# Turning the memory rows inside the values' blocks, and ScalarE's softmax work ahead of the layer norm's in the last dilated head

### What does this kernel compute?

```python
# first block, layer 0
mem_n = rmsnorm(mem, mem_norm_g)                       # 256 x 1024
h = rmsnorm(x, norm_g[0])
q, k, v, f_logit, q_mem, z = split_cols(h @ fox_w_in, [...])
main = fox_attention(q, k, v, f_logit, b_f)            # 12 heads of 128
memo = mem_cross_attention(q_mem, mem_n, w_kv)         # 4 heads, keys and values from mem_n
x = x + concat(main, memo) * silu(z) @ w_out
# second block
q, k, v, glu_in, gates = split(rms_norm(x) @ w_in)
for g, (window, dilation) in enumerate(((128, 1), (512, 4), (2048, 16))):
    outs[g], m[g], l[g] = dilated_group_attention(q[g], k[g], v[g], bias, window, dilation)
w = l * exp(m - max over groups)
a = sum(w * o) / sum(w)                                # 4 joined heads
c = silu(layer_norm(causal_depthwise_conv(glu(glu_in))))
mixed = g_a * (a @ w_attn_out) + g_c * (c @ conv_pw_w)
out = mixed @ w_out
```

### Which lines change?

At the start, TensorE no longer turns the first four memory chunks inside the gate's block. It turns chunks 0 to 3 after the first value block and chunks 4 to 7 after the second. ScalarE makes the high parts inside the value blocks' turns, and VectorE copies the gate out ahead of all the low parts. TensorE waits for that copy only before it writes the bank that it was in, at the tenth matmul of the value blocks. In the last dilated head ScalarE's layer norm step 7 is moved from before the second exponentials, their store and the copy of the first values to after them, ahead of the load.

```diff
 def value_turns(L):                       # ScalarE
     for b in range(HEADS):
         ...
         split("val" + str(L), 0, b)
+        if L == 0 and b < 2:
+            for c in range(4 * b, 4 * b + 4):
+                mem_high(c)
...
 split("fox", 0, 2)
 act.wait_ge(taken0, 2)
-for c in range(KC):
-    mem_high(c)
 z_and_v("fox", 0, 0)
...
-                    if h == JOINED - 1:
+                    if h == JOINED - 1 and b != 7:
                         layer_norm(b)
...
                     if b == 7:
                         d_exp(h, 1)
                         d_store(h, 1)
                         d_vtok(h, 0)
+                        if h == JOINED - 1:
+                            layer_norm(7)
                         d_load(h, 0)
...
-dve.wait_ge(taken0, 2)                    # VectorE
-for c in range(4):
-    mem_low(c)
 arrived("fox", 0, 2)
 tt(z[0][:], proj[fox.bank(2)][:], rms[:], ALU.mult).then_inc(evac, 1)
-for c in range(4, KC):
+dve.wait_ge(taken0, 2)
+for c in range(KC):
     mem_low(c)
...
-def first_mem(c):                         # TensorE
-    if c == 5:
-        pe.wait_ge(mem_scaled, MT)
-        pe.wait_ge(taken0, 2)
-        pe.wait_ge(rms_ready, 1)
-        pe.wait_ge(b_out, 2)
-        for x in range(4):
-            turn_mem(x)
-products("fox", 0, 2, 2, H, each=first_mem)
+products("fox", 0, 2, 2, H)
...
+                    if L == 0 and (x, j) == (0, NT - 1):
+                        pe.wait_ge(evac, PH["fox"].g(0, 2) + 1)
                     mm(y, Hh[:, x, at], high[:, c, :], start=(x == 0), stop=False)
...
 pe.wait_ge(taken0, 3)
+pe.wait_ge(b_out, 2)
+pe.wait_ge(evac, PH["fox"].g(0, 1) + 1)
 for b in range(HEADS):
-    if b == 0:
-        pe.wait_ge(evac, PH["fox"].g(0, 2) + 1)
...
     values_of(0, b)
     if b == 0:
+        pe.wait_ge(mem_scaled, MT)
+        pe.wait_ge(rms_ready, 1)
+        for x in range(4):
+            turn_mem(x)
+    if b == 1:
         for x in range(4, KC):
             pe.wait_ge(mem_lo, x - 3)
             turn_mem(x)
```

### What did one profiled run look like?

How to read it: one execution, slowest core, us unless ns; L and a number is a source line. 1 busy time by engine, 2 the same in 40 slices (tenths; PEclk the granted TensorE clock), 3 DMA queues, 4 the chain that set the end, 5 groups by cost and what they waited for, 6 DMA issues and landing times.

```text
span 1885.4 us, 23623 instructions
## 1 busy us (share of the span) xinstructions
PE 1850.5 (98%) x8452; PEld 1504.9 (80%) x8452; DVE 838.7 (44%) x1481; ACT 728.0 (39%) x1147; POOL 770.0 (41%) x362
## 2 busy tenths in 40 slices
PE   7999999999999999999999999998999989999998
PEld 6887777888888777888888888867788778888887
DVE  6024334443110454443259989936323364445202
ACT  5333333333233454433343143337232364444323
POOL 3444344443444333444444343313344444444442
PEclk9999999999999999999999999999999999999999
DMA  5333332333333323333333533312333323333332
GB/s 157 115 87 82 92 89 79 96 89 89 100 89 112 90 79 90 89 89 91 99 91 99 108 84 90 79 36 71 90 94 100 96 72 90 100 91 98 112 93 98
DMA packets 293551, 174.22 MB, mean 92 GB/s; under 512 B 16369, under 2 KB 280073, under 8 KB 293473
## 3 DMA queue, kind: packets, MB, share of 16 engines
q1 hardware_dynamic: 280528, 165.17, 30.9%
q0 software_dynamic: 2448, 7.93, 1.7%
q10 hardware_dynamic: 10496, 0.07, 0.3%
HBM read 170.95 MB, written 2.20 MB: 92 GB/s over the span
## 4 chain that ended last, share of the span: by engine, by line
PE 93%; DVE 3%; DMA 2%; ACT 2%; issue 1%; POOL 0%; SPq 0%; DVEq 0%; ACTq 0%; POOLq 0%
PE proj L1808 22%; PE proj L1810 22%; PE proj L1809 22%; PE A L1903 1%; PE PV L1936 1%; PE A L2058 1%; PE A L2060 1%; PE A L2059 1%; PE A L2338 1%; PE A L2337 1%; PE A L2339 1%; DVE A L1491 1%; PE PV L1940 1%; PE A L1909 1%; PE A L1919 1%; PE A L1999 1%
## 5 line engine op out<-in xcount | busy, mean ns | idle before, releaser
L520 POOL TENSOR_TENSOR wlo<-wraw,whi 128x1024 fp32r<-128x1024 f32 (+1 forms) x305 | 724.5, 2378 | 1051.1 <-ACT whi L635 1050.3
L635 ACT ACTIVATE whi<-wraw 128x1024 fp32r<-128x1024 f32 (+1 forms) x304 | 318.4, 1048 | 772.7 <-DMA wraw<-w_in 173.2
L1808 PE MATMUL proj<-Hh,whi 128*128 128x512 f32 x1448 | 584.2, 403 | 0.7 <-DVE uv L1744 0.5
L1810 PE MATMUL proj<-Hh,wlo 128*128 128x512 f32 x1448 | 565.9, 391 | 0.0
L1809 PE MATMUL proj<-Hl,whi 128*128 128x512 f32 x1448 | 565.2, 390 | 0.0
L1808 PEld LDWEIGHTS proj<-Hh,whi 128*128 128x128 f32 x1448 | 272.9, 188 | 62.8 <-issue 5.5
L1809 PEld LDWEIGHTS proj<-Hl,whi 128*128 128x128 f32 x1448 | 272.9, 188 | 60.8 <-issue 6.5
L1810 PEld LDWEIGHTS proj<-Hh,wlo 128*128 128x128 f32 x1448 | 272.4, 188 | 57.8
L1491 DVE SCALAR_TENSOR_TENSOR A<-cin,dwT,A 128x512 f32<-128x512 f32 x232 | 175.1, 755 | 6.8
L1808 PE MATMUL proj<-Oh,whi 128*128 128x512 f32 x256 | 101.0, 394 | 0.0
L1810 PE MATMUL proj<-Oh,wlo 128*128 128x512 f32 x256 | 99.7, 389 | 0.0
(11 more groups left out here) (433 smaller groups left out, 2749.5 us busy)
## 6 DMA issues: line engine op xcount, KB each, us to landing
wraw<-w_in SPq DMA_DIRECT2D x68, 512.0 KB, 3.8
wraw<-fox_w_in SPq DMA_DIRECT2D x57, 512.0 KB, 3.8
wraw<-ret_w_in SPq DMA_DIRECT2D x44, 512.0 KB, 3.8
wraw<-w_up SPq DMA_DIRECT2D x44, 512.0 KB, 3.9
wraw<-w_out SPq DMA_DIRECT2D x40, 512.0 KB, 3.9
wraw<-w_down SPq DMA_DIRECT2D x22, 512.0 KB, 3.6
wraw<-w_mem_kv SPq DMA_DIRECT2D x16, 512.0 KB, 4.0
wraw<-conv_pw_w SPq DMA_DIRECT2D x8, 512.0 KB, 3.9
```

Of the source, the lines that this page charges most:

```text
L520: pool.tensor_tensor(wlo[s][:, 0:r, :], wraw[s][:, 0:r, :], whi[s][:, 0:r, :].bitcast(F32), ALU.subtract).then_inc(w_lo, 1)
L635: f(whi[s][:, 0:r, :], wraw[s][:, 0:r, :], ACT.Copy).then_inc(w_hi, 1)
L1808: mm(dst, whi[s][:, c, :], xh, start=(first and c == 0), stop=False)
L1810: ins = mm(dst, wlo[s][:, c, :], xh, start=False, stop=(last and c == chunks - 1))
```

### How fast was the old version?

| | before |
|---|---|
| median of 3 runs | 1887.58 us (1885.61 to 1887.77) |
| profiled execution, its own time | 1887.11 us |
| its span in the trace | 1885.4 us |
| mean granted TensorE clock | 0.995 |
| PE busy | 1850.5 us (98%) |
| DVE, ACT, POOL busy | 838.7, 728.0, 770.0 us |

### What was predicted before the run?

TensorE, busy for 98% of the span, was taken as the bound, so only its queue's waits counted: 2.7 us at the start plus 0.6 us in the last head, 3.3 us in total, giving 1884.3 us, range 1882.6 to 1886.2.

### Faster or slower?

Change in run time: -0.35%.

| | before | changed |
|---|---|---|
| median | 1887.77 us (7 runs, 1885.61 to 1890.37) | 1881.23 us (7 runs, 1878.49 to 1883.64) |
| ratio, 95% interval | | 0.9965 (0.9953 to 0.9977) |
| profiled execution, its own time | 1887.11 us | 1882.43 us |
| its span in the trace | 1885.4 us | 1880.8 us |
| its mean granted clock | 0.995 | 0.995 |

What follows compares the result with a forecast made beforehand.

Steps and rivals of the forecast that it cites:

- the start gives 2.7 us: At the start, TensorE's 1.7 and 1.4 us waits go and 0.3 us comes: 2.8 us, taken as 2.7 us.
- 0.3 us in the prediction: At the start, the gate's copy ends near 45.3 us, some 0.3 us after TensorE reaches the shared bank.
- most of the 4.9 us wait in the last head would only move: In the last head, values copied 3.8 us earlier, but TensorE then waits about 4 us for the scaled scores.
- the last head gives only 0.6 us: In the last head, the statistics' load and ScalarE's chain through layer norm to the third mix block come 0.6 us earlier.
- ScalarE issues that after both pieces of work: In the last head, the statistics' load follows exponentials and copy (3.1 us) and layer norm (3.8 us): 1295.5 us, before 1296.11.
- a term that the prediction put at nothing: GpSimd's: In the last head, the sum has no GpSimd term; ScalarE's chain from the load onwards moves by 0.6 us.
- its second term: The last head's part of the predicted gain, 0.6 us.

### Why was the prediction right on the start and too small on the last head?

**That the start gives 2.7 us was right.** TensorE waited 1.7 us for the bias rows and 1.4 us for the gate's copy, and both waits are gone. A wait of 0.2 us at the gate's bank came instead, 0.3 us in the prediction. At the last head, 1,200 us later, everything stood 2.66 us earlier, 0.2 us of it from ahead of the changed place. From a VectorE operation ahead of that place to the last value matmul behind it, the new start took 80.8 and 81.0 us in two traces and the old one 83.5 and 83.6 us, with the same granted clocks. With the start changed alone, the kernel took 1884.63 us beside 1887.97 (ratio 0.9984, 0.9975 to 0.9994), and nothing later gave it back.

**That most of the 4.9 us wait in the last head would only move was right.** TensorE's 4.9 us wait was for ScalarE's copy of the values. The copy came 3.8 us earlier, that wait fell to 1.1 us, and 3.0 us stood at the turning of the scaled scores, where the prediction had about 4.

**That the last head gives only 0.6 us was wrong: it gave 1.9 us.** The first step that failed is "ScalarE issues that after both pieces of work", said of the load that brings the row statistics back from DRAM, the two pieces being the softmax's exponentials and copy, and step 7 of the layer norm. The program order says so, but the trace doesn't. ScalarE's work itself ended where the prediction put the load: its next weight rounding started 7.7 us after the one of step 7, and the predicted 1295.5 us is 7.8 us after the one of before. The load went out at 1291.23 us, in the last tanh, ahead of the two `Ch` copies (1291.76 to 1292.90 us) that stand before it. It has a wait of its own for the store alone, which now lay 3.1 us back instead of 1.6 and so no longer held it. The last wait ahead of it in the program that was still to be met is the tanh's, for a product that ended at 1291.19; that this set the 1291.23 fits, but no run tests it. So the load came 2.2 us earlier against ScalarE's work, the scaling of the scores 1.9 us, and the third mix block 1.9 us.

**The second step that failed is a term that the prediction put at nothing: GpSimd's.** It moved ScalarE's chain from the load onwards by the load's 0.6 us alone. VectorE's merge of the statistics works on 8 columns, 0.24 us for a pair of operations, but it was held for the rest of GpSimd's 2.4 us instruction in both kernels. Before, its first operation started at 1299.09 us and ended at 1300.12, with GpSimd's at 1300.10, and the scaling came 1.5 us after that. In the changed kernel three operations passed ahead of GpSimd's instruction, the fourth and fifth took 1.93 us, and the scaling came 0.77 us after its end. So the 1.87 us by which the scaling moved are two parts: 0.73 us, since the merge's first three operations and the exponentials after them were ahead, and 1.14 us, since GpSimd's instruction itself ended earlier. It follows ScalarE's next weight rounding. In the kernel before, ScalarE stood idle for 1.03 us ahead of that rounding, behind the load's wait for the store, and in the changed kernel it didn't. With the weight rounding that releases GpSimd put behind the scaling, the same pair took 0.25 us and the scaling started 1.9 us earlier still. The Trainium skill, "SBUF — State Buffer", section "Who interferes with whom", says that a VectorE instruction with two SBUF inputs contends with a GpSimd instruction that reads SBUF, and that the order of issue decides which one blocks; the 1.93 and 0.25 us agree.

With the load made to wait for the two copies, the gain of the last head fell to 0.58 us. That it is the predicted number is in part luck: the merge then stood wholly behind GpSimd's instruction, as before, and that instruction ended 0.55 us earlier, because ScalarE's rounding did. The prediction had neither in its sum.

**The main cause of the measured outcome** is thus the sum of two shifts of TensorE that the traces show, 2.7 us by the last head (0.2 of it not the change's) and 1.9 us in it, 4.6 us between the two profiled executions. The predicted sum was 3.3 us, and its second term was a third of what it measured. That term makes 1.3 us of the 3.3 us by which the gain exceeds the predicted one. The other 2.0 us are not in this pair of traces.

**The measured gain is larger still, 6.6 us (4.3 to 8.9), and 9.1 us at the second taking (5.7 to 10.8).** The prediction took one execution's clock for that of all. TensorE's granted clock fell in some executions and not in others. With the last head changed alone, TensorE's matmuls behind a 1.9 us wait for the gate ran at a spacing of 0.43 us instead of 0.23 until 47.6 us, about 1.6 us lost; two other traces, with a wait of 1.4 us at the same place, lost nothing. A second pair of traces of the two kernels, unedited, differs by 7.9 us and not 4.6. Of that, 1.7 us arose ahead of the changed place, where the changed kernel's first matmuls ran at 0.23 us of spacing and those of the kernel before at 0.43 us until 15 us. A trace with the old start did the same as the changed kernel there, so this is not the change's doing. The mean granted clock rose from 0.9936 (56 executions) to 0.9955 (13) with the whole change, and between executions of the same kernel 0.001 of it goes with 0.9 us, so the rise goes with some 1.7 us. The sizes agree, but that is not a cause shown. The Trainium skill, "TensorE: Matmul & The Clock Gate", section "Part 1: The HAM clock gate (the "warmup" mystery)", describes two levels that the engine's recent activity chooses between; the spacings of 0.43 and 0.23 us agree with such a pair. Whether the change brings the better mean clock, and by which stall, stays open: the first profiled execution of the changed kernel shows low clocks in nearly the same places as before (near 1225, 1300 and 1510 us), and the second near 1300 and 1510.

### What carries over to other kernels?

Read when a DMA is issued from its own row in the trace, and not from its place in the engine's program: here it went out ahead of copies that it didn't depend on. Holding it back behind them cost 1.3 us of a 1.9 us gain, though 0.6 us of that came from the later weight rounding and GpSimd's instruction behind it. Where a chain of tiny VectorE operations sits on the critical path, look at what GpSimd does at that moment, and put the work that releases it behind the chain. And one pair of profiled executions doesn't give a gain to the microsecond: two traces of the same changed kernel stood 3.8 us apart at the last head, 1.8 us of it from ahead of the changed place. Count from a mark ahead of the change to one behind it, inside each trace.

### What did the runs show of the hardware?

- A DMA on ScalarE's queue was issued 0.52 to 0.53 us ahead of the start of ACTIVATE instructions that precede it in the program, in every trace where the layer norm's copies stand between (1286.15 us before and 1291.23 us in the changed kernel), but not where it was made to wait for them (1292.06 us, behind them).
- A pair of VectorE operations on 8 columns took 1.93 us beside GpSimd's low part of a weight block and 0.25 us without it.
- TensorE's first matmuls, near 13 us, were spaced 0.23 us in three of eight traces and 0.43 us in five, with either start, and VectorE's `rms` operation came at 27.35 to 27.43 us in the three and at 29.05 to 29.62 us in the five.
- TensorE's clock between 30 and 40 us was 0.83 in the first traces of both kernels and 1.00 in the second trace of the changed one; distances along the last head's chain repeated within 0.05 us from one trace to the next of the same kernel, while the time at which the rounding of its step 7 started differed by up to 3.8 us (1285.06 and 1281.23 us).
